# A transformer layer on eight cores: weight slabs released by the first slab, parts turned in fours, v tiles weighed in pairs

## The diff under test

The second and later slab pairs wait for the first half pair (`first_landed`) instead of the second gather. The buffer for parts has four places instead of two, and the four transposes of a group stand together, after the u rows of the item that follows. V tiles are weighed two at a time in the loop, and the two idle products (`keep_busy(2)`) between the last tiles are gone.

```diff
-        parts = part(z_own, 0, 2 * P, "p (b a) -> p b a", a=P)
+        parts = (part(z_own, 0, P), part(z_own, P, P), q_t[:, 0, :], q_t[:, 1, :])
...
                 if n == 1:
-                    sp.wait_ge(x_landed[1], 16)
+                    sp.wait_ge(first_landed, 16)
...
                 act.wait_ge(parts_ready, n + 1)
-                if n >= 2:
-                    act.wait_ge(parts_turned, n - 1)
-                act.activation(parts[:, n % 2, :], ps[:, 7, 0:P], ACT.Copy).then_inc(parts_copied, 1)
+                if n >= 4:
+                    act.wait_ge(parts_turned, n // 4)
+                act.activation(parts[n % 4], ps[:, 7, 0:P], ACT.Copy).then_inc(parts_copied, 1)
...
-            def turn_parts(n):
-
-                pe.wait_ge(parts_copied, n + 1)
-                if n % 4 == 0 and n:
-                    pe.wait_ge(dots_ready, n // 4)
-                pe.transpose(ps[:, 6, n % 4 * P:(n % 4 + 1) * P], parts[:, n % 2, :], ident).then_inc(parts_turned, 1)
+            def turn_parts(group):
+
+                pe.wait_ge(parts_copied, 4 * group + 4)
+                if group:
+                    pe.wait_ge(dots_ready, group)
+                for n in range(4):
+                    last = pe.transpose(ps[:, 6, n * P:(n + 1) * P], parts[n], ident)
+                last.then_inc(parts_turned, 1)
...
                         swap_weights((item - 8) // 4)
+                    if item >= 5 and item % 4 == 1:
+                        turn_parts((item - 5) // 4)
                     dot_parts(where[item - 1], item - 1)
-                if item >= 2:
-                    turn_parts(item - 2)
...
                     dot_parts(at, item)
-                    turn_parts(item - 1)
-                    turn_parts(item)
-                if item >= LEAD - 1:
-                    weigh(item - (LEAD - 1))
-            for n in range(TILES - LEAD + 1, TILES):
+                    turn_parts(TILES // 4 - 1)
+                if item >= LEAD and (item - LEAD) % 2 == 0:
+                    weigh(item - LEAD)
+                    weigh(item - LEAD + 1)
+            for n in range(TILES - LEAD, TILES):
                 if n == TILES - LEAD + 1:
                     swap_weights(TILES // 4 - 2)
                 if n == TILES - 10:
                     swap_weights(TILES // 4 - 1)
                 weigh(n)
-                if TILES - 6 <= n < TILES - 4:
-                    keep_busy(2)
...
-                dve.wait_ge(parts_turned, 4 * group + 4)
+                dve.wait_ge(parts_turned, group + 1)
```

## The program it belongs to

```python
def blk(args):
    xb, ib, gb = args                      # tokens, picked experts, gates
    pre = jnp.einsum('td,tkd->tk', xb, u_tab[ib])
    act = jax.nn.gelu(pre, approximate=False) * gb
    return jnp.einsum('tk,tkd->td', act, v_tab[ib])
...
x = x + peer_ffn(rms_norm(x, ffn_norm[l]), peer_wq[l], peer_subkeys[l], peer_u[l], peer_v[l])
return rms_norm(x, final_norm)
```

## Where the time went without the edit

| what | value |
|---|---|
| time, median of 3 runs | 437.61 us (436.78 to 439.67) |
| the profiled execution: its time, span of its slowest core | 437.53 us, 435.7 us |
| busy: TensorE, VectorE, ScalarE | 85%, 39%, 25% of the span |
| bytes moved by DMA, mean rate | 140.39 MB, 322 GB/s |
| the halves of the first slab pair, issued at 1.7 and 2.3 us: issue to landing | 8.7 and 13.6 us (least and most) |
| SyncE's wait for an x gather ahead of the second pair | 11.7 us, until 17.77 us |
| TensorE's first projection product | at 20.3 us |
| chain that ended last: TensorE, DMA | 55%, 34% of the span |

### Profiler output for the unedited kernel

The page is one execution under the profiler, slowest core; times in us unless marked ns, Lnnn a source line. Parts: engine busy times, 40 slices in busy tenths (PEclk is TensorE's granted clock), DMA queues, the critical chain, the costliest instruction groups (busy, mean ns, idle before and its releaser), DMA issues.

```text
span 435.7 us, 9091 instructions; the slowest of 8 cores (428.5 to 435.7 us)
## 1 busy us (share of the span) xinstructions
PE 369.2 (85%) x3892; PEld 252.7 (58%) x3892; DVE 171.3 (39%) x417; ACT 107.0 (25%) x217; POOL 74.6 (17%) x87
## 2 busy tenths in 40 slices
PE   7199999999999999956576588799999999888774
PEld 7187787777754667841122156687776666556310
DVE  5455844222545122210300755987253433323201
ACT  2202301200045220000001025586533333223200
POOL 4000300000000000000100147443244444340000
PEclk9689999999999999998768678999999999999969
DMA  7799999999999999999999999999999999999991
GB/s 214 242 283 322 351 350 334 344 340 341 344 340 337 342 350 332 343 345 344 346 344 334 343 332 328 344 317 338 335 319 326 317 341 321 325 333 329 327 340 49
DMA packets 16670, 140.39 MB, mean 322 GB/s; under 512 B 3463, under 2 KB 4009, under 8 KB 4653
## 3 DMA queue, kind: packets, MB, share of 16 engines
q1 hardware_dynamic: 6430, 80.65, 54.7%
q0 software_dynamic: 9904, 58.02, 39.7%
q10 hardware_dynamic: 296, 1.14, 0.9%
HBM read 150.21 MB, written 0.26 MB: 345 GB/s over the span
## 4 chain that ended last, share of the span: by engine, by line
PE 55%; DMA 34%; DVE 7%; issue 2%; ACT 2%; POOL 0%; DVEq 0%; POOLq 0%; ACTq 0%
PE ps L687 17%; DMA ring<-in_weights 14%; DMA ring<-in_v_tab,swapped 9%; DMA ring<-in_u_tab,wanted 8%; PE ps L1023 8%; PE ps L674 6%; PE ps L1035 4%; PE ps L926 3%; PE ps L904 3%; DMA ring<-in_x_t,ages 3%; PE ps L1118 3%; PE ps L829 1%; PE ps L819 1%; DVE first L1539 1%; PE ps L1044 1%
## 5 line engine op out<-in xcount | busy, mean ns | idle before, releaser
L687 PE MATMUL ps<-xg,ring 128*128 128x256 f32 x320 | 73.5, 390 | 11.3 <-DVE xg L1259 11.3
L687 PEld LDWEIGHTS ps<-xg,ring 128*128 128x128 f32 x320 | 61.6, 195 | 23.1 <-issue 14.7
L1023 PEld LDWEIGHTS ps<-consts,ring 128*128 128x128 f32 x480 | 52.9, 143 | 24.0 <-DMA ring<-in_u_tab,wanted 12.7
L1023 PE MATMUL ps<-consts,ring 128*128 128x128 f32 x480 | 61.1, 281 | 5.4 <-DMA ring<-in_u_tab,wanted 4.5
L1118 PE MATMUL ps<-ring,vx 128*32 128x512 f32 x224 | 30.4, 614 | 3.6 <-DMA ring<-in_v_tab,swapped 3.6
L674 PE MATMUL ps<-ring,uq 128*32 128x256 f32 x256 | 22.5, 510 | 12.7 <-DMA ring<-in_weights 11.9
L470 POOL DMA_INDIRECT ring<-in_u_tab,wanted x26 | 25.7, 989 | 37.9 <-PE ps L1118 15.2
L615 ACT ACTIVATE vx<-ps 128x512 f32<-128x512 f32 x44 | 24.3, 600 | 29.0 <-PE ps L1023 29.0
L615 ACT ACTIVATE conv<-ps 128x512 f32<-128x512 f32 x42 | 23.7, 600 | 24.4 <-PE ps L1023 24.4
L1601 DVE COPY conv<-ps 128x512 f32<-128x512 f32 x22 | 15.2, 692 | 35.9 <-PE ps L1023 35.8
L449 POOL IOTA rs_row<- 128x128 f32 x1 | 0.2, 238 | 165.3 <-DVE uq L1476 165.3
(11 more groups left out here) (337 smaller groups left out, 456.3 us busy)
## 6 DMA issues: line engine op xcount, KB each, us to landing
ring<-in_weights SPq DMA_DIRECT2D x37, 2048.0 KB, 28.3
ring<-in_weights SPq DMA_DIRECT2D x2, 1024.0 KB, 11.2
conv<-in_subkeys ACTq DMA_DIRECT2D x1, 1024.0 KB, 14.6
ring<-in_x_t SPq DMA_DIRECT2D x1, 512.0 KB, 4.8
ring<-in_u_tab,wanted POOLq DMA_INDIRECT x26, 33.3
ring<-in_v_tab,swapped POOLq DMA_INDIRECT x21, 37.7
hops<-uq POOLq DMA_DIRECT2D x8, 32.0 KB, 9.8
out<-vx SPq DMA_DIRECT2D x2, 128.0 KB, 1.8
```

What stands on the lines that cost most here:

```text
L687: last = pe.matmul(ps[:, m % 2, 0:W], slab(n)[:, c * P:(c + 1) * P], xg[:, c, :], start=(c == 0), stop=(c == NC - 1))
L1023: last = pe.transpose(ps[:, turn_bank(4 * at + q), i * P:(i + 1) * P], row(m)[:, c * P:(c + 1) * P], ident)
```

## Expected

The prediction took the long queue of the 16 DMA engines to bound the kernel, so only bytes and gaps count: 437.6 - 2.5 (gap filled) + 0.7 (low clock at the end) = 435.8 us, range 432.8 to 438.8 us.

## Measured

The kernel now needs 3.2% more time.

The changed kernel takes 453.81 us (median of 10 runs, 448.88 to 458.16) against 437.81 us (10 runs, 436.78 to 439.85). The ratio is 1.032, 95% interval 1.028 to 1.037: slower by 3.2%.

A forecast was written before the change was run, and what follows sets the result against it.

The forecast's parts named there:

- holding every second v row one item longer: Weighing v tiles in pairs: saves some microseconds of TensorE, delays every second v row; neither shows with 38 us of rows queued.
- the early slabs: At the start, 16 to 20 us: slabs released at 10 to 13 us fill 2.9 us without transfers, gaining about 2.5 us.
- the later start of TensorE: At the start: x gathers share engines with slabs, TensorE starts at 22 to 24 us, not 20.3; the 28 us queue absorbs it.
- The way to a slower time that was named as the strongest: If TensorE paces 20 to 120 us, gathers 5 us late plus 2 us low clock: about 443 us; slower by over 1%: 0.13.
- The parts in fours: Turning four parts together: with weighing in pairs saves some microseconds of TensorE, which does not show with 38 us of rows queued.
- The idle products: Last four tiles: without them the clock may stay low, 1.94 instead of 1.07 us a tile; up to 2 us, counted 0.7.

## Afterwards

### Why the prediction was wrong

**The main cause.** The forecast was almost no change, 435.8 us in a range from 432.8 to 438.8 us; the kernel took 453.81 us, slower by a ratio of 1.032. The cause is the weighing of v tiles in pairs, by way of GpSimd: two slots come free at once, GpSimd issues four gathers in a row, 1.26 us apart (before, 1.9 to 2.9 us on core 5), and on the cores of one die each such burst holds up ScalarE and TensorE. The kernel before with only GpSimd's wait for these slots changed, so that it too sent four in a row, and TensorE's program untouched, took 456.11 us (ratio 1.043, 1.018 to 1.068). The changed kernel with its v tiles weighed one at a time took 429.95 us (ratio 0.983). With its gathers split into two and two, while TensorE weighed in pairs as in the changed kernel, it took 435.33 us (ratio 0.998).

**The step that failed.** The prediction said that holding every second v row one item longer does not show, because 38 us of rows are queued. That held on core 1, which paid no hold-up: there the last tile came 2.5 us earlier in spite of it. But it asked only whether the queue would run empty, and not how the gathers would be grouped and what their issue does to other engines. The size of that missing term on core 5 is an estimate: eight waits of ScalarE of 4.0 us ahead of its copy of the products of a tile, where 1.4 us is usual before (22.7 us over 16 waits), so about 8 x 2.6 = 21 us. The span of core 5 grew by 16 us (433.1 to 449.1 us), with the gain of the early slabs in it.

**It was read from one core.** All rows came from core 1, the slowest before. There the last stage waits for rows from DMA, and TensorE was busy 76.0 us of 80 from 320 to 400 us. On cores 4 to 7 the kernel before had it busy 79.6 to 80.0 us of the same 80. They ended 1.3 us or more before core 1, so they did not set the time, yet TensorE on them had almost no slack to absorb a hold-up. Their trace before had a warning as well: on core 5, while GpSimd issued more than ten gathers in a row, ScalarE waited 8.56 us for a copy (line 581) with no engine or queue of its core to blame, which the profile calls "remote", and on core 1 the same instruction, amid the same kind of burst, waited 0.31 us. Timeline of core 5 of the kernel before:

```profile
264.06 0.99 POOL L470 DMA_INDIRECT ring<-in_u_tab,wanted  x1 [0.27 <-issue]
265.31 0.99 POOL L470 DMA_INDIRECT ring<-in_u_tab,wanted  x1 [0.27 <-issue]
266.57 0.99 POOL L470 DMA_INDIRECT ring<-in_u_tab,wanted  x1 [0.27 <-issue]
...
269.65 0.38 ACT L581 ACTIVATE uq<-ps 128x256 f32<-128x256 f32 x1 [8.56 <-remote]
```

and of core 1:

```profile
262.93 0.99 POOL L470 DMA_INDIRECT ring<-in_u_tab,wanted  x1 [0.27 <-issue]
263.94 0.38 ACT L581 ACTIVATE uq<-ps 128x256 f32<-128x256 f32 x1 [0.31 <-PE ps L674]
```

Waits put down to "remote" stand in the trace before on cores 4 to 7 only, which is the die that lost. That the burst caused this wait was not tested by itself.

**The early slabs.** Said: 2.9 us of idle DMA filled, 2.5 us gained, and the later start of TensorE absorbed by the queue. The gain came in: the kernel before with only this change had a ratio of 0.991, which is 1.9 to 5.7 us, and the DMA share of core 1 from 18 to 20 us rose from 0.02 to 0.99. TensorE of core 1 started 5.0 us later in the changed kernel (25.3 us, where 22 to 24 us were forecast), and yet the core ended 2.4 us earlier. The way to a slower time that was named as the strongest, a late start carried to the end with a low clock on top, did not come about; the loss came another way.

**The parts in fours.** Said: not to be seen. The kernel before with only them had a ratio of 0.996 (0.992 to 1.001), so this stays open by up to 3.7 us. With slabs and parts both in and the idle products out, the changed kernel with tiles weighed one at a time gained 1.7% (0.4 to 3.0%). That interval still holds the 2.5 us of the forecast; whether the parts or the missing idle products add to it was not settled.

**The idle products.** Said: without them the low clock may cost 0.7 us. On core 1 it cost nothing: the last five tiles took 1.06 us each, as before, after two slower ones of 1.82 and 1.66 us; before, three were slow (1.93, 1.94 and 1.61 us). What it cost on core 5, which set the time, was not measured by itself.

### What to carry to other kernels

Work that frees buffers in pairs can also make the refills go out in fours, as here. Where GpSimd gathers feed the kernel, look at the spacing of their issues before and after, not only at the depth of the queue, and spread the releases. Read the stage of a change on a core of each die: here the slowest core was bound by DMA, while others, 1 to 7 us ahead, had TensorE busy all the time and took over the end at the first disturbance.

### What the runs showed of the hardware

Gathers issued by GpSimd without a pause held up other engines of the same core, on the cores of one die only: ScalarE began a copy 2.2 to 3.2 us after TensorE had ended the products it waited for, and TensorE went on in pieces of 0.60 us with pauses of 0.86 us. A hold-up ended 2.33 to 2.43 us after the start of the fourth gather, eight times out of eight on core 5. In the main comparison it was cores 4 to 7; on the two chips of the experiments, by the waits put down to "remote", cores 0 to 3. The bursts of four were issued on both dies. GpSimd itself was not slowed: in the changed kernel 59 of the 64 gathers of core 5 and 57 of core 1 took 0.98 to 1.00 us to issue.

By which way the issue reaches the other engines is open. The Trainium skill (DMA: Bandwidth & Descriptors, section "SWDGE vs HWDGE vs iDMA") says that GpSimd's cores compute the descriptors of its transfers and append them to rings in SBUF. If each gather is a burst of such writes, they may be what delays the other engines; that is an inference, and no run here shows it. The Trainium skill (SBUF — State Buffer, section "SBUF: two separate sides", the note on the "DVE blocks DMA" trap) describes the converse, in which VectorE, during some of its instructions, keeps GpSimd from writing descriptors. That does not explain the loss here: on core 5 the longest issue of a gather took 1.41 us both before and after. Why one die is spared, and which one will be, was not tried.
